# Key-code matmuls cut from 128 to 33 contraction rows, and the buffers' zeroing dropped

### What does this kernel compute?

```python
eidx = jnp.take_along_axis(cidx, pos, axis=-1)      # 128 experts for each token, of 128 x 128
gate = jax.nn.softmax(top, axis=-1)
def block(args):
    h_t, idx, g = args
    u = jnp.take(expert_u, idx, axis=0)
    act = jax.nn.gelu(jnp.einsum('td,tkd->tk', h_t, u), approximate=False)
    vv = jnp.take(expert_v, idx, axis=0)
    return jnp.einsum('tk,tkd->td', g * act, vv)
```

### What does the change do?

The code columns and the two tables are cut to partitions 0 to 32 in the three kinds of matmul that use them: the spreading of the first key, the test of the second key, and the turned one-hot. The partitions beyond 32 of the two code buffers are no longer read, and VectorE no longer fills the buffers with zeros before it sets row 32 to one.

```diff
             def code_of(q):
-                return code[q // CG % len(code)][:, q % CG, :]
+                return code[q // CG % len(code)][0:33, q % CG, :]
...
                 for i in range(4):
-                    last = mm(bank(0, i * P, (i + 1) * P), first_w[:, i, :], code_of(q), start=True, stop=True)
+                    last = mm(bank(0, i * P, (i + 1) * P), first_w[0:33, i, :], code_of(q), start=True, stop=True)
...
-                mm(bank3(5 + q % 2, 4), code_of(q), second_w, start=True, stop=False)
+                mm(bank3(5 + q % 2, 4), code_of(q), second_w[0:33], start=True, stop=False)
...
-                mm(bank3(7, 4), code_of(q), first_w, start=True, stop=True).then_inc(turned, 1)
+                mm(bank3(7, 4), code_of(q), first_w[0:33], start=True, stop=True).then_inc(turned, 1)
...
             settle()
-            r(V.memset(view(code_at[0], 2 * KTOP), 0.0))
-            settle()
             V.memset(code[0][32:33], 1.0).then_inc(code_one, 1)
             dots(ndot[0], LATE - 12)
             dve.wait_ge(digits_saved, 16 * TB)
-            r(V.memset(view(code_at[1], 2 * KTOP), 0.0))
-            settle()
             V.memset(code[1][32:33], 1.0).then_inc(code_one, 1)
             dots(LATE - 12, LATE)
```

### Where does the old version spend its time?

How to read it: one execution, slowest core, us unless ns; L and a number is a source line. 1 busy time by engine, 2 the same in 40 slices (tenths; PEclk the granted TensorE clock), 3 DMA queues, 4 the chain that set the end, 5 groups by cost and what they waited for, 6 DMA issues and landing times.

```text
span 1894.4 us, 27687 instructions
## 1 busy us (share of the span) xinstructions
PE 1816.5 (96%) x10817; PEld 1397.1 (74%) x10817; DVE 1299.0 (69%) x2206; ACT 353.3 (19%) x778; POOL 722.7 (38%) x780
## 2 busy tenths in 40 slices
PE   3899999999999999999999999999999999999997
PEld 3777787787875458888888888887876666656664
DVE  5865666666662422598999995699986666666666
ACT  3022222222222021011111111276630000000001
POOL 2002211222211002365444443447674555644572
PEclk8799999999999999999999999999999999999999
DMA  9956656765591964889999999987559999999997
GB/s 394 420 220 265 220 198 269 289 241 213 218 359 55 408 238 179 329 317 409 392 410 402 409 388 409 392 273 227 174 199 409 408 409 409 409 409 409 409 408 286
DMA packets 126969, 610.09 MB, mean 322 GB/s; under 512 B 17920, under 2 KB 18048, under 8 KB 103808
## 3 DMA queue, kind: packets, MB, share of 16 engines
q1 hardware_dynamic: 68800, 330.86, 44.9%
q0 software_dynamic: 57344, 274.76, 37.6%
q10 hardware_dynamic: 704, 2.78, 0.4%
HBM read 603.61 MB, written 4.72 MB: 321 GB/s over the span
## 4 chain that ended last, share of the span: by engine, by line
PE 59%; DMA 19%; DVE 17%; POOL 3%; issue 2%; ACT 1%; SPq 0%; DVEq 0%; ACTq 0%; POOLq 0%
PE ps L1498 23%; PE ps L1075 15%; DMA arena<-in_u_rows,arena 10%; DVE arena L1903 7%; PE ps L1124 6%; DMA arena<-in_v_dense 3%; PE ps L1163 3%; DMA arena<-in_ada 2%; DVE arena L1559 2%; PE ps L1472 2%; PE ps L1315 2%; PE ps L1444 2%; POOL arena L632 2%; DMA arena<-in_w_in 1%; POOL arena L691 1%
## 5 line engine op out<-in xcount | busy, mean ns | idle before, releaser
L1498 PE MATMUL ps<-arena 128*128 128x368 f32 x1536 | 477.4, 473 | 7.9 <-DMA arena<-in_v_dense 7.2
L1498 PEld LDWEIGHTS ps<-arena 128*128 128x128 f32 x1536 | 300.6, 196 | 183.2 <-DMA arena<-in_v_dense 11.8
L1979 DVE SCALAR_TENSOR_TENSOR arena<-arena 128x944 f32<-128x944 f32 x254 | 305.2, 1202 | 174.1 <-DMA arena<-in_v_rows,arena 173.0
L1431 PE MATMUL ps<-arena 128*128 128x256 f32 x1792 | 387.7, 379 | 1.7 <-DMA arena<-in_u_dense 1.6
L1431 PEld LDWEIGHTS ps<-arena 128*128 128x128 f32 x1792 | 340.2, 190 | 48.6 <-DMA arena<-in_u_dense 2.5
L632 POOL DMA_INDIRECT arena<-in_u_rows,arena x256 | 260.6, 1018 | 292.0 <-DVE arena L1903 261.5
L632 POOL DMA_INDIRECT arena<-in_v_rows,arena x256 | 273.0, 1066 | 206.8 <-DVE arena L1979 183.1
L1075 PE MATMUL ps<-arena 128*128 128x256 f32 x1440 | 348.0, 386 | 2.5 <-DMA arena<-in_w_in 2.5
L1903 DVE SCALAR_TENSOR_TENSOR arena<-arena,ps 128x1152 f32<-128x1152 f32 x208 | 276.8, 1347 | 46.5 <-DMA arena<-in_u_rows,arena 45.9
L1075 PEld LDWEIGHTS ps<-arena 128*128 128x128 f32 x1440 | 261.6, 190 | 40.4 <-DMA arena<-in_w_in 3.9
L1538 DVE SCALAR_TENSOR_TENSOR arena<-arena 128x2048 f32<-128x2048 f32 x60 | 143.6, 2394 | 33.8 <-DMA arena<-in_ada 33.6
(11 more groups left out here) (273 smaller groups left out, 1705.1 us busy)
## 6 DMA issues: line engine op xcount, KB each, us to landing
arena<-in_ada SPq DMA_DIRECT2D x96, 1024.0 KB, 7.4
arena<-in_v_dense SPq DMA_DIRECT2D x128, 552.0 KB, 8.7
arena<-in_u_dense SPq DMA_DIRECT2D x128, 448.0 KB, 7.2
arena<-in_w_in SPq DMA_DIRECT2D x45, 1024.0 KB, 7.4
arena<-in_w_tail SPq DMA_DIRECT2D x32, 1024.0 KB, 9.2
arena<-in_w_in SPq DMA_DIRECT2D x12, 512.0 KB, 16.8
arena<-in_u_rows,arena POOLq DMA_INDIRECT x256, 9.6
arena<-in_v_rows,arena POOLq DMA_INDIRECT x256, 11.8
```

Of the source, the lines that this page charges most:

```text
L1431: last = mm(bank(5 + j % 2, 0, T), w[:, k, :], h2T[:, k, :], start=(k == 0), stop=(k == KU - 1))
L1498: last = mm(sums(b)[:, g, :], dense[:, b, j // 2, :, j % 2], w[:, g * VG:(g + 1) * VG], start=(j == 0), stop=(j == NKEYS - 1))
L1979: stt(total[b], row, w, total[b], ALU.mult, ALU.add).then_inc(v_sum, 1)
```

### How long did it take before?

| | |
|---|---|
| time, median of 3 runs | 1897.32 us (1896.17 to 1899.05) |
| the profiled execution's own time, its span | 1896.17 us, 1894.4 us |
| TensorE matmuls busy | 1816.5 us (96%) |
| TensorE weight loads busy | 1397.1 us (74%) |
| VectorE busy | 1299.0 us (69%) |
| ScalarE, GpSimd busy | 353.3 us (19%), 722.7 us (38%) |
| chain that ended last, by engine | PE 59%, DMA 19%, DVE 17%, POOL 3%, issue 2% |

### What was expected?

The prediction took early groups as nearly filling both TensorE and VectorE and later ones as bound by TensorE; +6 us early and +14 later made +20, giving 1917 us, range 1904 to 1930.

### Did it help?

New time over old: 1.0137, so slower.

The changed kernel took 1925.7 us (median of four executions; 1919.5 to 1928.7) against 1897.6 us. The ratio is 1.0137, with a 95% interval of 1.0109 to 1.0165, so it is slower by 1.4%. The ratios here are not quotients of the medians, from which they differ by some 0.1% at most; the 25 executions of the changed kernel that were timed took 1913.9 to 1931.4 us. The profiled execution has a span of 1919.5 us against 1894.4.

The account below looks back on a forecast made before the run.

Parts of the forecast that it names:

- The short matmuls last as long as the full ones.: Expert-selection stage: three matmuls cut from 128 contraction rows to 33 keep their streamed and weight columns, so each lasts as before.
- 0.4 us for a change there and back: Between 33-row and 128-row matmuls on TensorE: 0.4 us per shape change there and back, below the two waits' 0.59.
- Early groups: About 33 early groups of expert selection: 1.55 us becomes 1.95, VectorE's work covers much; +0.2 us each, +6 us.
- Later groups: 27 groups with token-weight matmuls mixed in: 0.8 us each would be 22 us; POOL limits the first third, so +14.
- The memsets count nothing.: Two 0.27 us memsets leave VectorE far ahead of expert selection, where VectorE waits for gathered rows anyway: counted as nothing.
- The stage behind starts later by that.: The stage after expert selection starts later by the whole +20 us.

### Why was the prediction right, and which part it left out?

The change cuts the key-code matmuls from 128 contraction rows to 33 and drops two memsets; the prediction was 1917 us, slower by 20, and the time is 1925.7 us against 1897.6 (ratio 1.0137). The main cause is the one it named: 33 rows take another shape of the array than the full one, and each change between that shape and the one-hot and token-weight matmuls of 128 rows ends the overlap of a weight load with the matmul before it. A difference of a single row shows it: with the matmuls of the kernel before cut to 65 rows the time was that of before (1.0009, 0.9992 to 1.0025), and with 64 rows it was 1.0091 (1.0074 to 1.0108) and 1.0104 in a second run. The weight loads of the one-hot matmuls stood idle for some 0.27 us, put down to issue, in each of the 64 groups after (17.5 us in all), as with 64 rows (16.8 us), and not at all before or with 65 rows. The changes of shape account for 16 to 17 us of the slowdown; most of the rest is a term that the prediction did not have, TensorE's clock.

The Trainium skill says in "TensorEngine Tiling (Array Packing)", section Key Properties, that changing the tiling mode drains the TensorE. The traces agree as far as they go: the load waits at 33 and 64 rows and not at 65 or 128; what the array does in those 0.27 us no run shows.

Step by step:

- **The short matmuls last as long as the full ones.** Right. The medians went from 379 to 376 ns for the second key's 512-column matmul and from 218 to 216 for the 128-column one, and the weight load from 98 to 94; only the turned one-hot's matmul rose, from 377 to 387. The Trainium skill says in "TensorE: Matmul & The Clock Gate", section LDWEIGHTS (loading the stationary operand), that a load's time goes by its columns and not by its rows; these loads, at 98 and 94 ns, agree.
- **0.4 us for a change there and back, less than the two waits of 0.26 and 0.33 us seen in another part of the kernel before.** The right kind of estimate, but too high: 0.30 us, of which 0.20 falls on the f32 matmuls entered and 0.10 on the bf16 ones. With the turned one-hot alone cut, one matmul of the six in a group, so that the neighbours of the change are a one-hot and a bf16 matmul, a group rose by 0.20.
- **Early groups: VectorE covers half of the 0.4, +6 us.** Right in the net and not in its parts: 33 groups went from 54.2 to 60.8 us, 0.20 each. Two sizes were off and cancelled, which is luck: the bare group rose by 0.30, and the longer groups swallowed waits of 0.10. Only some of these were VectorE's: before, TensorE's matmuls had stood idle 0.7 us for VectorE's maximum and 0.9 us for key codes from DMA in these groups, and the spreading's weight loads had waited 0.2 us for ScalarE in 14 of them. VectorE, 97% busy before in the window 1240 to 1260 us, fell to 87%, and the chain through these groups moved to TensorE.
- **Later groups: 0.8 us each, of which GpSimd's slack in the first third takes a part, +14 us.** The part grew by 15.1 us, near the forecast by luck: the cost of a group was put too high, and the clock, which was left out, made up for it. A group paid 0.61, not 0.8: one that waits for nothing took 2.44 us before and 3.04 after. Some 40% of that was covered, and not in the first third only but all through the stage: before, two groups took 5.33 us where 4.88 would have done, as token weights waited for what GpSimd makes (from 1311 us on in every second group), and that wait now lies inside the longer group, so two groups went from 5.33 to 6.08 us. That gives 0.37 us a group, or 10 us for 27 of them; the kernel with 64 rows, whose clock held, shows just that: 85.4 us against 75.4 for this part.
- **The clock: left out.** The step that was missing. In the changed kernel's profile TensorE's granted clock fell to half (1.2 of 2.4 GHz) shortly after two waits of 0.77 and 0.66 us, and stayed there for some 14 us; the later groups then took 90.5 us, 5.1 more than with 64 rows. With 33 rows and the memsets put back it stayed for over 20 us and the part took 95.0. On one chip 33 rows took 1926.2 us at a mean clock of 0.978 to 0.981 and 64 rows 1916.5 at mostly 0.986, with the same instructions in the same order but for the row count. At like clocks the two take the same: in 3 of 25 executions of the changed kernel the mean clock was 0.986 or 0.987, and these took 1913.9 to 1915.1 us, while 64 rows at 0.980 and 0.981 took 1921.8 and 1925.9. So 16 to 17 us of the slowdown (6.6 early, 10 late) are shape changes, and most of the rest is the clock, more in some executions than in others.
- **The memsets count nothing.** Right: with them put back into the changed kernel the ratio was 1.0144 (1.0125 to 1.0162) against 1.0137.
- **The stage behind starts later by that.** Right: from the first product with `expert_v` to the end took 494.9 us before and 495.9 after. Nothing was won back.

Two things stay open. The stage began 2.4 us later after (1225.2 against 1222.8 us), which the change doesn't explain: with other kernels of this series, 65 rows included, it began at 1224.0 to 1228.1. And why the clock holds more often with 64 rows than with 33 was not found. The two waits alone do not decide it: in the kernel before they were longer (1.32 and 0.77 us), and the clock held. It fell for a short stretch with 65 rows as well (0.58 from 1284 to 1288 us).

### What carries over to other kernels?

Cutting the contraction of a matmul saves nothing by itself, and where its neighbours use the full array it costs: look in the profile for weight loads with idle time put down to issue, and count the changes of shape in a group, not the matmuls that were cut. Where the unused rows hold zeros, keep them, or keep enough (65 here) that the shape stays. Price the change in the part where TensorE ends the chain, and see first which wait of another engine the longer group will swallow: here it swallowed a third of the cost early and some 40% late.

### What did the runs show of the hardware that was not expected?

The boundary is sharp: with 64 and 33 rows the load behind waits (some 0.27 us), with 65 it does not, though the trace writes 65*128 for them. The price of a change went with what is entered: 0.20 us for an f32 matmul, 0.10 for a bf16 one. And TensorE's granted clock fell to half here although no wait just ahead was longer than 0.8 us: in all three profiles with 33 rows in every key-code matmul, and in neither with 64 rows, whose waits there were the same.
